# The low parts of the K and Q weights on VectorE instead of GpSimd in the attention heads

## The edit

GpSimd no longer makes low parts in the heads. In heads 1 to 6 VectorE makes K's half within `kq_sums`, between the reduction of K's squares and `q_low` (head 0 did so before). After the first two score tiles of every head, where it had passed the count on, VectorE now makes the second half itself (`rest_low`).

```diff
--- before.py
+++ after.py
@@ -381,7 +381,7 @@
 
 
         WARM_UP = 8
-        POOL_UNITS = [1, U_HEAD] + [U_HEAD + 2 + 2 * h for h in range(H)]
+        POOL_UNITS = [1, U_HEAD]
 
 
         landed, loads = {U_POOL: 16}, [16, 0, 0, 0]
@@ -580,17 +580,6 @@
                 pool.tensor_tensor(w_low_buf[u % 2][:, :], raw[u % 2][:, :], w_high_buf[u % 2][:, :].bitcast(F32), ALU.subtract)\
                     .then_inc(pool_low, 1)
 
-            def split_low_halves(h, u):
-
-                if h >= 2:
-                    pool.wait_ge(half_high, h + 1)
-                    pool.tensor_tensor(w_low_buf[1][:, 0:UNIT // 2], raw[1][:, 0:UNIT // 2], w_high_buf[1][:, 0:UNIT // 2].bitcast(F32),
-                                       ALU.subtract).then_inc(half_low, 1)
-                pool.wait_ge(half_low, h + 1)
-                pool.wait_ge(w_high, u + 1)
-                pool.tensor_tensor(w_low_buf[1][:, UNIT // 2:], raw[1][:, UNIT // 2:], w_high_buf[1][:, UNIT // 2:].bitcast(F32),
-                                   ALU.subtract).then_inc(pool_low, 1)
-
             split_low(POOL_UNITS[0])
 
             pool.wait_ge(bias_rows_ready, 2)
@@ -627,7 +616,6 @@
                     expand(h + 1)
                 if h == 0:
                     split_low(POOL_UNITS[1])
-                split_low_halves(h, POOL_UNITS[2 + h])
             add_blocks(1)
 
 
@@ -1007,6 +995,12 @@
                 src = raw[s] if src is None else src
                 dve.wait_ge(w_high, u + 1)
                 dve.tensor_tensor(w_low_buf[s][:, 0:cols], src[:, 0:cols], f32(w_high_buf[s][:, 0:cols]), ALU.subtract)\
+                   .then_inc(w_low, 1)
+
+            def rest_low(u):
+
+                dve.wait_ge(w_high, u + 1)
+                dve.tensor_tensor(w_low_buf[1][:, UNIT // 2:], raw[1][:, UNIT // 2:], f32(w_high_buf[1][:, UNIT // 2:]), ALU.subtract)\
                    .then_inc(w_low, 1)
 
             def pass_low(n):
@@ -1364,8 +1358,7 @@
 
             def kq_sums(n, k_bank, q_bank, first):
                 kq_reduce(n, k_bank, ksq_turned, 0)
-                if first:
-                    half_low_of(n + 1)
+                half_low_of(n + 1)
                 q_low(n)
                 kq_reduce(n, q_bank, qsq_turned, 1)
                 kq_add_eps(n)
@@ -1501,7 +1494,7 @@
                 dve.wait_ge(t_landed, 16 * h + 16)
                 scores(h, 0)
                 scores(h, 1)
-                pass_low(h + 2)
+                rest_low(U_HEAD + 2 + 2 * h)
                 if first:
                     split_low(U_HEAD + 3, 0, 1024)
                 combine(h, 0)
@@ -1535,7 +1528,7 @@
             dve.wait_ge(t_landed, 16 * last + 16)
             scores(last, 0)
             scores(last, 1)
-            pass_low(H + 1)
+            rest_low(U_WO)
             combine(last, 0)
             o_low(0)
             o_low(1)
```

## What the kernel has to compute

```python
kv = _rmsnorm(x, kv_norm) @ w_kv
k_sh = _rmsnorm(kv[..., :QK_WIDTH].reshape(b, s, N_HEADS, 2, HEAD_DIM), k_norm)
v_sh = kv[..., QK_WIDTH:].reshape(b, s, N_HEADS, V_DIM)
...
q = (h @ w_q).reshape(b, s, N_HEADS, 2, HEAD_DIM)
q = _rmsnorm(q, q_norm) * (HEAD_DIM ** -0.5)
sc = jnp.einsum('bqhcd,bkhcd->bhcqk', qi, k) + bias
p = jax.nn.softmax(sc, axis=-1)
a = p[:, :, 0] - lam * p[:, :, 1]
o = _rmsnorm(jnp.einsum('bhqk,bkhe->bqhe', a, v), subln) * (1.0 - lambda_init)
```

## The kernel as it stood

| | |
|---|---|
| median of 3 runs | 950.75 us (950.38 to 952.45) |
| the profiled execution's own time | 951.35 us |
| its span | 949.4 us |
| TensorE busy | 938.5 us (99%) |
| VectorE busy | 684.7 us (72%) |
| ScalarE busy | 469.6 us (49%) |
| GpSimd busy | 86.7 us (9%) |
| TensorE in the chain that ended last | 84% |
| VectorE in the chain that ended last | 7% |
| granted TensorE clock | 1.00 |

### Profiler output for the unedited kernel

The page is one execution under the profiler, slowest core; times in us unless marked ns, Lnnn a source line. Parts: engine busy times, 40 slices in busy tenths (PEclk is TensorE's granted clock), DMA queues, the critical chain, the costliest instruction groups (busy, mean ns, idle before and its releaser), DMA issues.

```text
span 949.4 us, 11753 instructions
## 1 busy us (share of the span) xinstructions
PE 938.5 (99%) x4463; PEld 774.5 (82%) x4463; DVE 684.7 (72%) x997; ACT 469.6 (49%) x611; POOL 86.7 (9%) x68
## 2 busy tenths in 40 slices
PE   8999999999999999999999999999999999999998
PEld 7888888888888887778888888888888888888887
DVE  5876766676677677988788876767766676676685
ACT  7644343333434436787777774534434433433441
POOL 3000000100000002112222220000000000010000
PEclk9999999999999999999999999999999999999999
DMA  7328682494465544323333222325586359238635
GB/s 256 104 89 236 157 227 97 100 262 131 121 169 160 159 90 112 88 75 92 91 91 91 77 88 90 89 89 139 172 222 177 106 119 262 89 89 222 177 89 133
DMA packets 99453, 128.86 MB, mean 136 GB/s; under 512 B 3320, under 2 KB 61992, under 8 KB 99408
## 3 DMA queue, kind: packets, MB, share of 16 engines
q1 hardware_dynamic: 85232, 98.31, 31.7%
q0 software_dynamic: 14080, 29.91, 17.4%
q10 hardware_dynamic: 96, 0.02, 0.0%
HBM read 126.11 MB, written 4.74 MB: 138 GB/s over the span
## 4 chain that ended last, share of the span: by engine, by line
PE 84%; DVE 7%; ACT 4%; issue 3%; DMA 2%; SPq 0%; DVEq 0%; ACTq 0%
PE bank L1586 26%; PE bank L1588 26%; PE bank L1587 26%; PE bank L1851 2%; PE bank L1841 1%; DVE w_low L1009 1%; DMA raw<-in_w_mlp_out_dram 1%; PE bank L1767 1%; ACT w_high L704 1%; PE bank L1880 1%; DMA work<-in_x_dram 1%; DVE raw L1157 1%; DVE a_low_buf L1018 1%; DVE a_low_buf L1092 0%; ACT w_high L641 0%
## 5 line engine op out<-in xcount | busy, mean ns | idle before, releaser
L1586 PE MATMUL bank<-h_high_buf,w_high 128*128 128x512 f32 x640 | 252.2, 394 | 0.0
L1588 PE MATMUL bank<-h_high_buf,w_low 128*128 128x512 f32 x640 | 249.4, 390 | 0.0
L1587 PE MATMUL bank<-h_low_buf,w_high 128*128 128x512 f32 x640 | 249.1, 389 | 0.0
L1586 PE MATMUL bank<-w_high,a_high_buf 128*128 128x512 f32 (+1 forms) x452 | 175.9, 389 | 0.4 <-DVE w_low L1009 0.4
L1588 PE MATMUL bank<-w_high,a_low_buf 128*128 128x512 f32 (+1 forms) x452 | 175.1, 387 | 0.0
L1587 PE MATMUL bank<-w_low,a_high_buf 128*128 128x512 f32 (+1 forms) x452 | 175.1, 387 | 0.0
L1009 DVE TENSOR_TENSOR w_low<-raw,w_high 128x2048 fp32r<-128x2048 f32 (+2 forms) x58 | 123.8, 2134 | 51.2 <-ACT w_high L704 31.6
L1586 PEld LDWEIGHTS bank<-h_high_buf,w_high 128*128 128x128 f32 x640 | 120.2, 188 | 27.1 <-issue 2.2
L1588 PEld LDWEIGHTS bank<-h_high_buf,w_low 128*128 128x128 f32 x640 | 120.1, 188 | 25.3
L1587 PEld LDWEIGHTS bank<-h_low_buf,w_high 128*128 128x128 f32 x640 | 120.3, 188 | 24.0
L713 ACT ACTIVATE work<-work 128x512 f32<-128x512 f32 x64 | 40.0, 632 | 177.4 <-DVE work L1076 177.4
(11 more groups left out here) (175 smaller groups left out, 1159.6 us busy)
## 6 DMA issues: line engine op xcount, KB each, us to landing
raw<-in_w_mlp_out_dram SPq DMA_DIRECT2D x24, 1024.0 KB, 6.8
raw<-in_w_mlp_out_dram POOLq DMA_DIRECT2D x24, 1024.0 KB, 8.5
raw<-in_w_mlp_in_dram SPq DMA_DIRECT2D x16, 1024.0 KB, 6.0
work<-in_w_mlp_out_dram SPq DMA_DIRECT2D x8, 1024.0 KB, 5.1
work<-in_w_mlp_in_dram SPq DMA_DIRECT2D x8, 1024.0 KB, 7.4
raw<-in_w_kv_dram SPq DMA_DIRECT2D x16, 512.0 KB, 4.2
xT<-in_w_mlp_out_dram SPq DMA_DIRECT2D x8, 1024.0 KB, 4.8
xT<-in_w_mlp_in_dram SPq DMA_DIRECT2D x8, 1024.0 KB, 7.6
```

The costliest lines, as they stand in the source:

```text
L1586: pe.matmul(acc, w_hi, m_hi, start=start, stop=False, skip_group_check=onto)
L1587: pe.matmul(acc, w_hi, m_lo, start=False, stop=False, skip_group_check=onto)
L1588: return pe.matmul(acc, w_lo, m_hi, start=False, stop=stop, skip_group_check=onto)
```

## A guess before measuring

TensorE was taken as all but saturated in the heads, so only VectorE's order could cost time: 5.4 us in heads 1 to 6 plus about 1.0 us in head 7, 950.75 + 6.4, about 957.2 us, range 953.8 to 959.8 us.

## Measured

Run time went up by 0.62%.

The changed kernel takes 957.17 us (median of 6 runs, 956.55 to 958.77) against 951.04 us for the kernel before in the same comparison: a ratio of 1.0062, with a 95% interval of 1.0050 to 1.0074. It is slower by 6.1 us. The profiled execution of after took 957.6 us, with a span of 955.8 us; the granted clock is 1.00 in it, as before.

What follows compares the result with a forecast made beforehand.

Steps and rivals of the forecast that it cites:

- That VectorE would need 1.14 us for each subtraction: VectorE, two 128x1024 subtractions more per head: each occupies it 1.14 us, as its subtraction for V does (474.25 to 475.39).
- That each of heads 1 to 6 would lose 0.9 us, 1.14 us less 0.25 us of slack between the norm and the load of the values' weights: Heads 1 to 6: K's half delays the previous head's norm; TensorE stalls about 0.9 us in each, 5.4 us together.
- That Q's half would end just before TensorE's next K matmul: After the first score tiles: the second half ends near 490.25, before TensorE's first K matmul at 490.42; it just fits.
- That the delay of Q's half would be absorbed by VectorE's later idle times, 1.66 and 1.38 us: Softmax behind Q's half: it slips about 1.1 us, which VectorE's idle 1.66 and 1.38 us later in the head absorb.
- That head 7 would lose 1.0 us, because the low parts of the W_O input were already holding TensorE up: Head 7: 1.14 us ahead of VectorE's low parts of the W_O input adds about 1.0 us.
- the 1.3 us in three waits: Head 7: TensorE's existing waits for VectorE's low parts of the W_O input, taken as 1.3 us in three waits.
- That removing GpSimd's work would by itself give back almost nothing: Heads: no TensorE wait is put down to GpSimd's subtractions, so their removal by itself gives back almost nothing.
- the other way that the prediction weighed: Eight heads: GpSimd's late halves hide some 0.4 us each, K's half fits idle time; about 947.5 us; chance of faster 0.07.
- the missing term of head 0: Head 0: the forecast sum had no loss for it, only 5.4 us for heads 1 to 6 and 1.0 us for head 7.

## Afterwards

### Why the prediction was right, and where two of its terms were not

The prediction was 957.2 us, 6.4 us over the 950.75 us known then; the kernel took 957.17 us, 6.1 us over the kernel before beside it (951.04 us). The direction and the mechanism held. That the number came out so close is luck: two terms erred in opposite directions by about the same amount.

The main cause is that VectorE makes K's half of the low parts behind the reduction of K's squares, in a stretch that has no gaps to speak of until the norm of the head before, on which TensorE's product with the values waits. The six heads 1 to 6 together became 4.13 us longer. With K's half put back on GpSimd and Q's half left on VectorE they were only 0.49 us longer than before (the kernel took 953.96 us, against 951.4 us for the kernel before beside it); with Q's half put back and K's half left they were 3.80 us longer (955.16 us). Moved ahead of that reduction, with Q's half on GpSimd, the same subtraction cost nothing (951.24 us). The other 2.1 us come from Q's half in the two outer heads, 1.12 us in head 0 and 1.02 us in head 7.

Point by point:

- *That VectorE would need 1.14 us for each subtraction.* Right: in head 0 the next operation starts 396.35 - 395.21 = 1.14 us later. The record of one is 1.22 us long. The Trainium skill, page "VectorE: DVE Perf Modes", section "The TRN2 errata — SBUF-src ops pay a fixed extra latency per instruction", gives (N + 151)/0.96 ns for a float32 `tensor_tensor` add, from which 1,224 ns is an estimate for N = 1024; the trace agrees with that for this subtraction, as the length of the record.
- *That each of heads 1 to 6 would lose 0.9 us, 1.14 us less 0.25 us of slack between the norm and the load of the values' weights.* The mechanism was right and the size was off: a head lost 0.69 us, of which K's half alone makes 0.63 us and Q's half alone 0.08 us, as the two kernels with one half put back measured. The slack was right as a net figure (0.94 - 0.69 = 0.25 us), but the norm came only 0.94 us later, not 1.14. These lines of the kernel before show why:

```profile
477.45 0.69 DVE L1356 TENSOR_REDUCE kq_sum_buf<-bank 128x8 f32<-128x512 f32 x1 [1.38 <-PE bank L1822]
478.23 0.75 DVE L1402 SCALAR_TENSOR_TENSOR a_low_buf<-bank,qk_gain,a_high_buf 128x512 fp32r<-128x512 f32 x1
478.98 0.69 DVE L1356 TENSOR_REDUCE kq_sum_buf<-bank 128x8 f32<-128x512 f32 x1
```

```profile
477.51 0.69 ACT L838 ACTIVATE a_high_buf<-bank,qk_gain 128x512 fp32r<-128x512 f32 x1
```

Before, 0.78 us lay between the starts of the reduction and of Q's low part (477.45 and 478.23), though a reduction holds VectorE for only 0.61 us (480.03 to 480.64 after). The 0.17 us between was a wait for Q's high part from ScalarE, which ended at 477.51 + 0.69 = 478.20. The timeline shows no idle time there, because the reduction's record (0.69 us) covers most of it. The inserted subtraction used it up, and 0.09 us more between Q's low part and the next reduction (0.75 us from start to start before, 0.66 us after). That is 1.14 - 0.17 - 0.09 = 0.88 us, which is what the norm's delay measured with K's half alone on VectorE; in the full change the reduction of K's squares itself started 0.07 us later. Six heads at 0.9 us made 5.4 us, against 4.13 us measured.

- *That Q's half would end just before TensorE's next K matmul.* Right: that matmul started 2.70 us behind the head's first score tile, as before.
- *That the delay of Q's half would be absorbed by VectorE's later idle times, 1.66 and 1.38 us.* Right but for 0.08 us a head in heads 1 to 6, with Q's half alone on VectorE. Wrong for head 0, which the sum left out. Those idle times were read from an inner head, and the sum took head 0 to have them. Its VectorE has no such gap from the scores to the reduction of K's squares, and the head became 1.12 us longer (1.11 us with Q's half alone on VectorE, 0.01 us with K's half alone).
- *That head 7 would lose 1.0 us, because the low parts of the W_O input were already holding TensorE up.* Right: it lost 1.02 us, and 0.98 us with Q's half alone on VectorE; the output projection's first matmul, which had waited 0.34 us for those low parts, waited 1.14 us. But the 1.3 us in three waits that the step rested on was misread: 0.68 us of it is a wait at 380.04 us, ahead of head 0, and head 7 held only 0.34 and 0.32 us of it.
- *That removing GpSimd's work would by itself give back almost nothing.* Right as far as was seen. With K's half on VectorE ahead of the reduction, where idle time absorbed it, GpSimd had six subtractions fewer, and the kernel took the time of the kernel before, with heads of 24.64 us as before. With Q's half off GpSimd the inner heads were 0.08 us longer, not shorter. So the other way that the prediction weighed, that GpSimd's late halves cost some 0.4 us a head which the waits do not show and the kernel would come to about 947.5 us, did not appear with either half. A kernel without any of GpSimd's subtractions in the heads and without a delay on VectorE wasn't run.

So the overestimate of the inner heads (5.4 against 4.13 us, 1.27 us too much) and the missing term of head 0 (1.12 us too little) cancelled.

### What to carry to other kernels

Before work is moved to an engine with idle time, find where in its order that idle time lies, and put the work in front of it: the same 1.14 us subtraction cost 0.63 us a head behind an idle time of 1.33 us and nothing ahead of it, when no other work had used that idle time up. Do this for each shape of the loop separately, since the first and the last iteration may have no such gap: here head 0 paid 1.12 us and head 7 1.02 us for work that the inner heads absorbed but for 0.08 us. And an order without gaps can still hide a wait under the end of a record, so look at the distance between starts too.

### What the runs showed of the hardware that was not expected

- The list of waits gives the inner heads' stall as 2.1 us in six waits, about 0.35 us each, while each head lost 0.69 us. TensorE's matmuls of 512 columns in one run start 0.23 us apart and have records of 0.39 us, so an idle time counted from the end of such a record misses 0.16 us; and the first matmul behind the wait took 0.10 us more (its record is 0.49 us long, and the next one starts 0.33 us behind it). With the 0.08 us that Q's half costs elsewhere in the head these make 0.69 us. The busy time of TensorE hides the same: head 3 grew by 0.69 us and the idle time in it by 0.32 us only. With K's half ahead of the reduction head 3 was 0.28 us longer than before, and TensorE shows as busy for all of its 24.92 us, as it did for all of the 24.64 us before. The Trainium skill, page "Perfetto Trace Analysis", section "Identifying the Most-Contended Engine", says that the busy share of matmuls is not a good measure of how close a kernel is to roofline, because pipelined instructions look smaller in the trace. This trace agrees that the share is no good measure; as for the reason, here a record (0.39 us) is longer than the distance between two starts (0.23 us).
- A wait that the trace names need not cost anything: in the changed kernel the load of the weights for the first K matmul was put down to Q's half with 0.37 us of idle time, and the matmul started 2.70 us behind the first score tile as it had before, with the same idle time put down to issue.
- A subtraction of 128x1024 took 2.46 us on GpSimd in the mean (with K's half back on it) and 1.22 us on VectorE. The Trainium skill, page "GPSIMD Engine Reference", section "3.1 Elementwise — side-by-side cycle accounting", gives a ratio of 1.96 for an add of twice as many elements; here it is 2.0. In the heads of the kernel before, no wait of TensorE's was put down to GpSimd, which was busy for 6.01 of the 24.64 us of head 3.
